# The norms of a two-layer decoder: square root and reciprocal in place of logarithm and exponential

## The chip, the core and the metric

The kernel runs on one core of a Trainium2 chip. The metric is the device time of one execution in microseconds, the median of several runs. A row of the profile gives one engine: PE is TensorE (PEld its weight loads), DVE is VectorE, ACT is ScalarE, POOL is GpSimd and SP is SyncE, which here only issues transfers.

## What is computed

A trunk of two decoder layers over 512 tokens of width 1024, all in float32. Each layer normalises twice, each time ahead of a block of work whose result is added to x:

```python
def rms_norm(t):
    tf = t.astype(jnp.float32)
    return (tf * lax.rsqrt(jnp.mean(tf * tf, axis=-1, keepdims=True) + EPS)).astype(t.dtype)

def adaln(t, shift, scale):
    return rms_norm(t) * (1 + scale[:, None, :]) + shift[:, None, :]
...
for layer in range(DEPTH):
    mod = cond @ w_mod[layer] + b_mod[layer]
    shift1, scale1, gate1, shift2, scale2, gate2 = jnp.split(mod, 6, axis=-1)
    h = adaln(x, shift1, scale1)
    y = gdn_mla_mixer(h, ...) if layer % 2 == 0 else rwkv7_time_mix(h, ...)
    x = x + gate1[:, None, :] * y
    h = adaln(x, shift2, scale2)
    x = x + gate2[:, None, :] * squared_relu_mlp(h, w_up[layer], w_down[layer])
```

So `adaln` runs four times. What matters here is the factor 1/sqrt(mean + eps), one number per token.

## The kernel before

The activations lie transposed: `xT` holds x as 8 tiles (KT = 8) of 128 features by 512 tokens, `hT` the normalised h in the same form. The program is written out by hand, one block of code per engine, and the engines meet at semaphores: `wait_ge` holds an engine until a semaphore has a value. Each engine works strictly in the order of its own block. There is no scheduler. `do(...)` issues an instruction and makes its engine wait until it is done; `do.tell(...)` does the same and lets its semaphore tell other engines too.

The four norms carry the index `idx` 0 to 3. Number 0 stands ahead of the mixer of layer 0, 1 ahead of its MLP, 2 ahead of the mixer of layer 1, 3 ahead of its MLP. All four are calls of the same two functions, both named `norm`: one in the block of ScalarE (line 1615), one in that of VectorE (line 1111). One norm goes like this:

- ScalarE loads an activation table ahead of time (line 1616) and squares the 8 tiles of x (line 1625), two buffers in turn. TensorE multiplies each by a matrix of ones, which sums over the features and spreads the sum over all 128 partitions of one PSUM bank (`norm_sums`).
- VectorE waits for `rstd_ready` and makes 8 products x * scale * rs (line 1115), 128x512 each. ScalarE adds the shift to each, as it comes (line 1631), and tells `h_ready`, for which TensorE and others wait.

The rest of the program makes no use of `rs[:, 0]` as these norms leave it, and the helper `rsqrt` also serves the per-head norms, which stay as they are.

Around norm 0 two more things matter. VectorE first finishes the modulation vector (`mod_finish`, lines 1105 to 1109) and then starts the products; after them it clears a buffer (line 1140) and works through blocks of the modulation weights (lines 1119 to 1122) that GpSimd fetches into a ring of two buffers, one fetch for each block that VectorE has finished. Then comes a small chain for the decay gates that goes from VectorE (lines 1150, 1151) to ScalarE (lines 1637 to 1640: exponential, logarithm, tanh, each from another table set) and back to VectorE (lines 1153 to 1157), and TensorE waits for it before `spread_gates`. After norm 2, VectorE mixes neighbouring tokens (lines 1518 to 1526), TensorE makes four low-rank products from the mixes, and ScalarE takes three of them through tanh and one through a copy (line 1863).

Of the kernel before, what the change touches and what calls it, by code (L numbers as in the profile page):

```python
# [15 lines left out]
ACT = mybir.ActivationFunctionType  # L16
# [4 lines left out]
D = 1024  # L21
# [24 lines left out]
LATE_FILLS = {1: [2] * 14, 2: [3, 3, 3, 3, 2, 2, 0, 1, 1, 1, 0, 0, 2, 2], 3: [2] * 14}  # L46
LATE_PREPS = {2: [0, 0, 0, 0, 0, 0, 1, 0, 0, 0, 0, 1, 0, 0], 3: [0, 0, 1, 0, 1, 0, 0, 1, 0, 1, 0, 0, 0, 0],
              4: [0] * 14}
LN_TABLE = "natural_log"

RING2_PAD = 459
LAYER0_REST, EARLY_BLOCKS = 16, 7
# [27 lines left out]
def build(nc, I, out):  # L80
    with ExitStack() as ctx:
        def sb(name, shape, dt=F32):
            return ctx.enter_context(nc.sbuf_tensor(name, shape, dt))

        def sem(name):
            return ctx.enter_context(nc.semaphore(name))

        PS = ctx.enter_context(nc.psum_tensor("PS", [P, 8, S], F32))
        cst = sb("cst", [P, NCONST])  # L90

        def cc(name):
            at, n = CONST_COLS[name]
            return cst[:, at:at + n]
# [3 lines left out]
        eps6, eps12, epsgn = (cc("eps")[:, j:j + 1] for j in range(3))  # L98
# [28 lines left out]
        rs = sb("rs", [P, 2, S])  # L127
# [82 lines left out]
        def place(at, *shape):  # L210
# [51 lines left out]
        sq_ready, sq_used, rstd_ready, h_ready = (  # L262
            sem("sq_ready"), sem("sq_used"), sem("rstd_ready"), sem("h_ready"))
# [768 lines left out]
        def _(dve):  # L1032
            do = Steps(dve, vec)
# [77 lines left out]
            def norm(idx):  # L1111
                half = idx % 2
                dve.wait_ge(rstd_ready, idx + 1)
                for k in range(KT):
                    do.tell(stt(hT[:, k], xT[:, k], modT[:, SCALE[half] + k:SCALE[half] + k + 1], rs[:, 0],  # L1115
                                ALU.mult, ALU.mult), hx_ready, idx * KT + k + 1)
# [20 lines left out]

            mod_finish(0, 0, 0, 16)
            norm(0)
            do.tell(dve.memset(cb[:], 0.0), cb_zeroed, 1)  # L1140
            dve.wait_ge(trig_ready, 1)
# [366 lines left out]
            mod_finish(0, 2, 16 + 2 * EARLY_BLOCKS, 48, at=5)  # L1508
            weight_sums(0)
            norm(1)  # L1510
            hooks = {v: (lambda b=b: late_block(b, 4 if b == 15 else None)) for b, v in enumerate(MOD_UNITS)}
            hooks[UNITS - 2] = lambda: mod_finish(1, 3, 0, 32)
            mlp(0, hooks)
            norm(2)

# [85 lines left out]
        def _(act):  # L1602
            do = Steps(act, act_)
            fn = act.activation
# [6 lines left out]
            def rsqrt(o, ps, scale, eps, sem_, value):  # L1611
                do(fn(o, ps, ACT.Ln, scale=scale, bias=eps))
                do.tell(fn(o, o, ACT.Exp, scale=-0.5), sem_, value)  # L1613

            def norm(idx):
                act.preload_act_table_set(LN_TABLE)
                for k in range(KT):
                    j = DOWN_TILES[k] if idx == 2 else k
                    if idx == 2:
                        act.wait_ge(x_done, k + 1)  # L1620
                    elif idx:
                        act.wait_ge(tile_taken, 4 + (8 if idx == 3 else 0) + k + 1)
                    if k >= 2:
                        act.wait_ge(sq_used, idx * KT + k - 1)
                    do.tell(fn(sq[:, k % 2], xT[:, j], ACT.Square), sq_ready, idx * KT + k + 1)  # L1625
                act.wait_ge(sq_used, idx * KT + KT)
                rsqrt(rs[:, 0], PS[:, 7 if idx else 6, :], 1.0 / D, eps6, rstd_ready, idx + 1)
                for k in range(KT):
                    act.wait_ge(hx_ready, idx * KT + k + 1)
                    at = SHIFT[idx % 2] + k  # L1630
                    do.tell(fn(hT[:, k], hT[:, k], ACT.Identity, bias=modT[:, at:at + 1]), h_ready, idx * KT + k + 1)  # L1631

            act.wait_ge(ang_ready, 1)
            do.tell(fn(tabq[C:P], tabq[C:P], ACT.Sin), trig_ready, 1)
            norm(0)
            act.wait_ge(rows_e, 1)
            do(fn(rE, rE, ACT.Exp))
# [13 lines left out]
            def first_half(m, base, rw, count, copies, prepare, settle, afterwards):  # L1651
# [3 lines left out]
                if 1 <= m <= count:  # L1655
                    act.preload_act_table_set(LN_TABLE)
                    settle(m - 1)
# [50 lines left out]
            def gdn_prepare(i):  # L1708
# [9 lines left out]
                for j, x in enumerate((qf, kf)):  # L1718
                    act.wait_ge(lat_taken, i * 3 + j + 1)
                    do.tell(fn(sq[:, j], x, ACT.Square), head_sq, i * 2 + j + 1)  # L1720
                act.preload_act_table_set(LN_TABLE)
                act.wait_ge(head_ss, i + 1)
# [23 lines left out]
            def norm_latents():  # L1746
# [4 lines left out]
                for j, x in enumerate((dq[:, 0], dq[:, 1], dkv)):  # L1751
                    do.tell(fn(lsq[:, j], x, ACT.Square), lat_sq, j + 1)
                act.preload_act_table_set(LN_TABLE)
                act.wait_ge(lat_out, 5)
# [17 lines left out]
            def square_heads(g):  # L1772
                act.preload_act_table_set(LN_TABLE)
                for h in range(g * 4, g * 4 + 4):
                    act.wait_ge(hq_out, h + 1)
                    if h >= 2:
                        act.wait_ge(hqs_out, h - 1)
                        act.wait_ge(kss_out, h - 1)
                    do.tell(fn(sqq[h % 2][0:QK], PS[0:QK, 3 if h % 2 else 6, :], ACT.Square), hq_sq, h + 1)  # L1779
                    act.wait_ge(hk_out, h + 1)  # L1780
                    kn = PS[0:C, 4 if h > 4 and h % 2 else 7, :]
                    do.tell(fn(sqk[h % 2][0:C], kn, ACT.Square), hk_sq, h + 1)
                    do.tell(fn(kT[h][0:C], kn, ACT.Copy, scale=hgains[0:C, 1:2]), kn_taken, h + 1)
                    if h % 4:
                        key_scale(h - 1)
                key_scale(g * 4 + 3)
                part = slice(g * 16, (g + 1) * 16)
                do.tell(fn(rqt[:, part], PS[:, 2, part], ACT.Ln, scale=1.0 / QK, bias=eps6), rq_ln, g + 1)
                do.tell(fn(rqt[:, part], rqt[:, part], ACT.Exp, scale=-0.5), rq_exp, g + 1)
                for h in range(g * 4, g * 4 + 4):  # L1790
                    do.tell(fn(rk[:, h % 4], rk[:, h % 4], ACT.Exp, scale=-0.5), k_rs, h + 1)
# [49 lines left out]
            def mlp(layer):  # L1841
                for v in range(UNITS):
# [7 lines left out]
                    for j, (x, step, tile_, t) in enumerate(((c11, 1, v, 0), (c21, 4, v + 16, 0), (c22, 6, v + 16, 1),  # L1850
# [3 lines left out]
                        do.tell(fn(hid[:, tile_, t * 256:(t + 1) * 256], x, ACT.Square), hid_ready, n + j + 1)  # L1854

            norm(1)
            mlp(0)
            norm(2)

# [16 lines left out]
            def rwkv_prepare(i):  # L1877
# [9 lines left out]
                do.tell(fn(zf[n % 3], PS[:, 4, :], ACT.Copy), proj_act, 20 + i * 6 + 6)  # L1887
                act.preload_act_table_set(LN_TABLE)
                act.wait_ge(head_ss, 4 + i * 2 + 1)
# [113 lines left out]
```

## Time and profile before

| what | value |
|---|---|
| median of 3 runs | 2179.68 us (2176.84 to 2181.72) |
| the profiled execution, its own time | 2182.18 us |
| its span, first to last instruction | 2180.1 us |
| TensorE busy | 1956.9 us (90%) |
| VectorE busy | 1242.8 us (57%) |
| ScalarE busy | 516.8 us (24%) |
| mean granted TensorE clock | 0.938 of full speed |

The span leaves out 2.1 us around the instructions. Busy shares are means over very different stages; what an instruction is worth depends on whether another engine was waiting for it at that point, which the chain of waits and the timeline tell.

### The profile page before, as it was taken

Reading aid. Unit: us, or ns where it says so; the run is one execution under the profiler, and the core shown is the slowest. Engines: PE = TensorE matmul, PEld = TensorE weight load, DVE = VectorE, ACT = ScalarE, POOL = GpSimd, SP = SyncE. Lnnn points to the kernel's source line nnn. Section 1 sums busy time; section 2 is a strip of 40 time slices with the busy share of each in tenths; the row PEclk is TensorE's granted clock in tenths of the full one; section 3 lists DMA queues with packets and bytes.
Section 4 is the critical chain, followed back from the end, with each engine's and each line's share of the span. In section 5 each row is a group of like instructions: output and inputs, shape, how many; then the busy total and the mean of one; then the engine's idle time right before and its main releaser. Section 6 shows DMA issues by size and latency. Waiting matters only on the chain.

```text
span 2180.1 us, 38461 instructions
## 1 busy us (share of the span) xinstructions
PE 1956.9 (90%) x16253; PEld 1371.4 (63%) x16253; DVE 1242.8 (57%) x2202; ACT 516.8 (24%) x897; POOL 37.3 (2%) x48
## 2 busy tenths in 40 slices
PE   1988977977898999999779999999986889999998
PEld 1335645534446888888525666666665358888887
DVE  6665626325665888766373445545554564546663
ACT  1332123344303232000202222322331033330000
POOL 0000000000010000000000000000000100000000
PEclk7889988987999999999889999999987899999999
DMA  6431000001062555332101101001100513232322
GB/s 224 148 116 40 21 33 2 26 0 39 22 229 59 175 173 169 101 93 81 54 10 52 34 24 34 24 26 29 43 2 2 207 44 97 78 97 78 97 78 78
DMA packets 216707, 160.16 MB, mean 73 GB/s; under 512 B 11992, under 2 KB 205019, under 8 KB 216412
## 3 DMA queue, kind: packets, MB, share of 16 engines
q1 hardware_dynamic: 205660, 115.80, 17.9%
q0 software_dynamic: 10880, 41.95, 5.4%
q8 instruction: 128, 2.10, 0.4%
q14 instruction: 39, 0.32, 0.1%
HBM read 155.62 MB, written 2.10 MB: 72 GB/s over the span
## 4 chain that ended last, share of the span: by engine, by line
PE 76%; DVE 14%; ACT 6%; DMA 2%; issue 2%; SPq 0%; DVEq 0%; ACTq 0%
PE PS L502 76%; DMA arena<-in_w_mod_dram 2%; DVE arena L1526 2%; DVE arena L1121 1%; DVE arena L1065 1%; ACT hT L1631 1%; DVE arena L1169 1%; ACT arena L1811 1%; ACT arena L1825 1%; DVE arena L1182 0%; ACT L1613 0%; DVE hT L1115 0%; DVE soft L1361 0%; SPq L387 0%; DMA arena<-in_w_in_dram 0%
## 5 line engine op out<-in xcount | busy, mean ns | idle before, releaser
L502 PE MATMUL PS<-arena 64*64 64x64 f32 (+4 forms) x12472 | 1226.9, 282 | 115.7 <-DVE arena L1182 23.4
L502 PEld LDWEIGHTS PS<-arena 64*64 64x64 f32 (+1 forms) x12472 | 886.4, 152 | 481.2 <-issue 299.4
L502 PE MATMUL PS<-hT,arena 128*128 128x256 f32 (+2 forms) x1888 | 552.0, 447 | 29.1 <-ACT hT L1631 15.0
L502 PEld LDWEIGHTS PS<-hT,arena 128*128 128x128 f32 (+1 forms) x1888 | 355.8, 191 | 178.0 <-issue 116.2
L1446 DVE TENSOR_TENSOR arena<-arena,PS 128x256 f32<-128x256 f32 x280 | 117.8, 421 | 139.3 <-PE PS L502 134.1
L1121 DVE SCALAR_TENSOR_TENSOR arena<-arena,cond 128x256 f32<-128x256 f32 x240 | 116.3, 485 | 8.6
L502 PE MATMUL PS<-sq,cst 128*128 128x512 f32 x152 | 85.3, 676 | 36.1 <-ACT sq L1625 30.5
L1853 ACT ACTIVATE arena<-arena 128x256 f32<-128x256 f32 x128 | 53.3, 416 | 256.1 <-DVE arena L1446 255.9
L1839 ACT ACTIVATE arena<-PS 128x256 f32<-128x256 f32 x40 | 15.4, 384 | 387.9 <-PE PS L502 387.9
L1413 DVE TENSOR_TENSOR arena<-arena 128x512 f32<-128x512 f32 x64 | 44.3, 692 | 94.6 <-PE PS L502 88.4
L1182 DVE SCALAR_TENSOR_TENSOR arena<-arena,PS 128x64 f32<-128x64 f32 x84 | 23.5, 280 | 109.4 <-PE PS L502 108.1
L1169 DVE TENSOR_TENSOR arena<-PS,cst 128x512 f32<-128x512 f32 x60 | 41.5, 692 | 59.7 <-PE PS L502 58.7
L502 PEld LDWEIGHTS PS<-sq,cst 128*128 128x128 f32 x152 | 26.9, 205 | 67.0 <-ACT sq L1625 47.1
L1625 ACT ACTIVATE sq<-xT 128x512 f32<-128x512 f32 x32 | 20.1, 629 | 154.5 <-PE PS L502 114.7
L1854 ACT ACTIVATE arena<-arena 128x256 f32<-128x256 f32 x128 | 53.3, 416 | 4.0
L1175 DVE TENSOR_TENSOR arena<-arena,PS 128x512 f32<-128x512 f32 x60 | 41.2, 687 | 17.0 <-PE PS L502 16.5
L1173 DVE TENSOR_TENSOR arena<-arena,PS 128x512 f32<-128x512 f32 x48 | 33.0, 687 | 24.0 <-PE PS L502 23.2
L502 PEld LDWEIGHTS PS<-cst,arena 64*64 64x64 f32 x1280 | 39.3, 135 | 10.7 <-issue 6.1
L1416 DVE TENSOR_TENSOR arena<-arena 128x512 f32<-128x512 f32 x64 | 44.3, 693 | 2.2
L1415 DVE TENSOR_TENSOR arena<-arena 128x512 f32<-128x512 f32 x64 | 44.3, 692 | 2.2
L1414 DVE TENSOR_TENSOR arena<-arena 128x512 f32<-128x512 f32 x64 | 44.3, 692 | 2.2
L502 PEld LDWEIGHTS PS<-ones,arena 128*128 128x128 f32 (+1 forms) x256 | 37.9, 235 | 11.8 <-ACT arena L1779 7.4
(236 smaller groups left out, 1267.8 us busy)
## 6 DMA issues: line engine op xcount, KB each, us to landing
arena<-in_w_mod_dram POOLq DMA_DIRECT2D x40, 1024.0 KB, 7.2
arena<-in_w_up_dram SPq DMA_DIRECT2D x128, 256.0 KB, 4.1
arena<-in_w_down_dram SPq DMA_DIRECT2D x128, 256.0 KB, 3.6
arena<-in_w_mod_dram SPq DMA_DIRECT2D x8, 1024.0 KB, 5.0
arena<-in_w_in_dram SPq DMA_DIRECT2D x16, 512.0 KB, 3.8
arena<-in_w_out_dram SPq DMA_DIRECT2D x4, 1024.0 KB, 6.1
arena<-in_rwkv_w_r_dram SPq DMA_DIRECT2D x8, 512.0 KB, 3.9
arena<-in_rwkv_w_k_dram SPq DMA_DIRECT2D x8, 512.0 KB, 4.0
```

What stands on the lines that cost most here:

```text
L502: return pe.matmul(o, l, r, start=first, stop=last)
L1121: do(stt(o, w[:, k], cond[:, k:k + 1], o, ALU.mult, ALU.add))
L1169: do.tell(tt(Pst, bank(1), over_chunks(level(lv)), ALU.mult), ps_ready, q)
L1175: do.tell(tt(XTs, XTs, bank(3), ALU.add), xt_ready, t0 + lv)
L1413: do.tell(tt(o[:, 0], w[:, 1, 0], w[:, 1, 1], ALU.add), sums_ready, 4 * u + 1)
L1414: do.tell(tt(o[:, 1], o[:, 0], w[:, 0, 0], ALU.subtract), sums_ready, 4 * u + 2)
L1415: do.tell(tt(o[:, 2], w[:, 0, 0], w[:, 1, 0], ALU.subtract), sums_ready, 4 * u + 3)
L1416: do.tell(tt(o[:, 3], w[:, 0, 1], o[:, 1], ALU.subtract), sums_ready, 4 * u + 4)
L1446: do.tell(tt(o, a, PS[:, bank, 0:256], ALU.add), prod_taken, n + step)
L1526: do.tell(stt(x[:, k], xx[:, k], col, hT[:, k], ALU.mult, ALU.add), xmix_ready, q * KT + k + 1)
L1853: do(fn(x, x, ACT.Relu))
L1854: do.tell(fn(hid[:, tile_, t * 256:(t + 1) * 256], x, ACT.Square), hid_ready, n + j + 1)
```

## The change

```diff
-LN_TABLE = "natural_log"
+LN_TABLE, ROOT_TABLE = "natural_log", "sqrt_and_others"
...
             def norm(idx):
                 half = idx % 2
                 dve.wait_ge(rstd_ready, idx + 1)
+                do(dve.reciprocal(rs[:, 0], rs[:, 0]))
                 for k in range(KT):
...
             def norm(idx):
-                act.preload_act_table_set(LN_TABLE)
+                act.preload_act_table_set(ROOT_TABLE)
                 for k in range(KT):
...
                 act.wait_ge(sq_used, idx * KT + KT)
-                rsqrt(rs[:, 0], PS[:, 7 if idx else 6, :], 1.0 / D, eps6, rstd_ready, idx + 1)
+                do.tell(fn(rs[:, 0], PS[:, 7 if idx else 6, :], ACT.Sqrt, scale=1.0 / D, bias=eps6), rstd_ready, idx + 1)
```

The logarithm of a norm becomes a square root of the same size; the table load and the exponential behind it are gone; VectorE takes the reciprocal of `rs` in place, 128x512, before its 8 products. The change is described as one of the three later norms. The functions that it touches serve all four, though, and the instructions of norm 0 change with the others.

In the changed text every line from 1114 on has a number higher by one. The order of the instructions moves at three places. First ScalarE from the squares of norm 0 to the gate chain (`rs` is the factor, `hT` the normalised tiles, `arena` the gate rows). Before:

```order
L1625 ACTIVATE sq<-xT 128x512 [waits sq_used,sq_ready] x6
L1612 ACTIVATE rs<-PS,cst 128x512 [waits sq_used,sq_ready]
L1613 ACT_TABLE_LOAD
L1613 ACTIVATE rs<-rs 128x512 [waits act_steps]
L1631 ACTIVATE hT<-hT,modT 128x512 [waits hx_ready,rstd_ready]
L1631 ACTIVATE hT<-hT,modT 128x512 [waits hx_ready,h_ready] x7
L1637 ACTIVATE arena<-arena 8x512 [waits rows_e,h_ready]
L1638 ACTIVATE small<-small 8x1 [waits act_steps]
L1639 ACT_TABLE_LOAD
```

And in the changed kernel:

```order
L1626 ACTIVATE sq<-xT 128x512 [waits sq_used,sq_ready] x6
L1628 ACTIVATE rs<-PS,cst 128x512 [waits sq_used,sq_ready]
L1632 ACTIVATE hT<-hT,modT 128x512 [waits hx_ready,rstd_ready]
L1632 ACTIVATE hT<-hT,modT 128x512 [waits hx_ready,h_ready] x7
L1638 ACT_TABLE_LOAD [waits rows_e]
L1638 ACTIVATE arena<-arena 8x512 [waits h_ready]
L1639 ACTIVATE small<-small 8x1 [waits act_steps]
L1640 ACT_TABLE_LOAD
```

A table load and an activation leave the norm, and a table load has come in front of the gates' exponential, behind the wait for VectorE's rows (`rows_e`).

Second, VectorE at norm 0, between the modulation vector and the cleared buffer, before:

```order
L1108 TENSOR_SCALAR modT<-modT 128x8 [waits vec_steps]
L1109 COPY cond_t<-cond 128x8 [waits vec_steps]
L1115 SCALAR_TENSOR_TENSOR hT<-xT,modT,rs 128x512 [waits rstd_ready,mod_ready]
L1115 SCALAR_TENSOR_TENSOR hT<-xT,modT,rs 128x512 [waits hx_ready] x7
L1140 MEMSET arena 128x1545 [waits hx_ready]
```

And in the changed kernel:

```order
L1108 TENSOR_SCALAR modT<-modT 128x8 [waits vec_steps]
L1109 COPY cond_t<-cond 128x8 [waits vec_steps]
L1114 RECIPROCAL rs<-rs 128x512 [waits rstd_ready,mod_ready]
L1116 SCALAR_TENSOR_TENSOR hT<-xT,modT,rs 128x512 [waits vec_steps]
L1116 SCALAR_TENSOR_TENSOR hT<-xT,modT,rs 128x512 [waits hx_ready] x7
L1141 MEMSET arena 128x1545 [waits hx_ready]
```

The reciprocal stands in front of the first product; the same single row is new at each of the other three norms.

Third, ScalarE behind norm 2, where line 1863 takes the low-rank products, before:

```order
L1631 ACTIVATE hT<-hT,modT 128x512 [waits hx_ready,h_ready] x7
L1863 ACTIVATE arena<-PS 64x512 [waits lora_out,h_ready]
L1863 ACTIVATE arena<-PS 64x512 [waits lora_out,lora_ready]
L1863 ACTIVATE arena<-PS 128x512 [waits lora_out,lora_ready]
L1863 ACTIVATE arena<-PS 32x512 [waits lora_out,proj_vec]
```

And in the changed kernel:

```order
L1632 ACTIVATE hT<-hT,modT 128x512 [waits hx_ready,h_ready] x7
L1864 ACT_TABLE_LOAD [waits lora_out]
L1864 ACTIVATE arena<-PS 64x512 [waits h_ready]
L1864 ACTIVATE arena<-PS 64x512 [waits lora_out,lora_ready]
L1864 ACTIVATE arena<-PS 128x512 [waits lora_out,lora_ready]
L1864 ACTIVATE arena<-PS 32x512 [waits lora_out,proj_vec]
```

One table load is new there, again behind a wait. Norms 1 and 3 lose their second load and gain none. TensorE's order is unchanged.

## Rows read from the trace of the kernel before

**Rows 1.** The page: the span, and the chain that ended last, by engine.

```profile
span 2180.1 us, 38461 instructions
...
PE 76%; DVE 14%; ACT 6%; DMA 2%; issue 2%; SPq 0%; DVEq 0%; ACTq 0%
```

**Rows 2.** Timeline, norm 1: start, duration, engine, line, operation, [idle before <- releaser].

```profile
657.41 0.69 ACT L1612 ACTIVATE rs<-PS,cst 128x512 f32<-128x512 f32 x1 [1.27 <-PE PS L502]
658.11 1.28 ACT L1613 ACT_TABLE_LOAD   x1
659.41 0.63 ACT L1613 ACTIVATE rs<-rs 128x512 f32<-128x512 f32 x1
660.14 6.26 DVE L1115 SCALAR_TENSOR_TENSOR hT<-xT,modT,rs 128x512 f32<-128x512 f32 x8 [8.76 <-ACT rs L1613]
```

**Rows 3.** Timeline, first products of norms 2 and 3.

```profile
1078.59 6.26 DVE L1115 SCALAR_TENSOR_TENSOR hT<-xT,modT,rs 128x512 f32<-128x512 f32 x8 [9.27 <-ACT rs L1613]
...
1772.42 6.26 DVE L1115 SCALAR_TENSOR_TENSOR hT<-xT,modT,rs 128x512 f32<-128x512 f32 x8 [8.33 <-ACT rs L1613]
```

**Rows 4.** Timeline, norm 0, ScalarE and VectorE.

```profile
68.26 0.63 ACT L1613 ACTIVATE rs<-rs 128x512 f32<-128x512 f32 x1
70.85 0.17 DVE L1105 TENSOR_TENSOR modT<-PS,bmodT 128x16 f32<-128x16 f32 x1 [9.79 <-PE PS L502]
...
71.47 6.26 DVE L1115 SCALAR_TENSOR_TENSOR hT<-xT,modT,rs 128x512 f32<-128x512 f32 x8
```

**Rows 5.** Chain that ended last, in order of time, behind norm 0: start, duration, what.

```profile
84.84 5.97 DMA arena<-in_w_mod_dram
...
95.71 0.69 DVE arena L1151
96.44 0.04 issue
96.48 0.64 ACT arena L1637
...
104.77 6.25 PE PS L502 x12
```

**Rows 6.** Timeline, TensorE at the gate rows.

```profile
104.77 6.24 PE L502 MATMUL PS<-arena,cst 8*128 8x512 f32 x12 [0.80 <-DVE arena L1157]
```

**Rows 7.** Timeline, ScalarE at the low-rank products behind norm 2.

```profile
1101.32 0.59 ACT L1863 ACTIVATE arena<-PS 64x512 f32<-64x512 f32 x1 [15.65 <-PE PS L502]
1108.18 0.59 ACT L1863 ACTIVATE arena<-PS 64x512 f32<-64x512 f32 x1 [6.28 <-PE PS L502]
```

**Rows 8.** Groups by shape, VectorE, one or two elements: count | busy us, mean ns.

```profile
L1370 DVE RECIPROCAL soft<-soft 128x1 f32<-128x1 f32 x16 | 2.6, 164 | 7.1 <-ACT arena L1811 7.0
L1363 DVE SCALAR_TENSOR_TENSOR soft<-soft,rqs 128x1 f32<-128x1 f32 x16 | 2.5, 158 | 0.5
...
L1370 DVE RECIPROCAL soft<-soft 128x2 f32<-128x2 f32 x8 | 1.3, 165 | 0.5 <-DVE soft L1363 0.3
L1363 DVE SCALAR_TENSOR_TENSOR soft<-soft,rqs 128x2 f32<-128x2 f32 x8 | 1.3, 160 | 0.3
```

**Rows 9.** Groups by shape, VectorE, wide tiles.

```profile
L1416 DVE TENSOR_TENSOR arena<-arena 128x512 f32<-128x512 f32 x64 | 44.3, 693 | 2.2
...
L1482 DVE TENSOR_TENSOR arena<-arena 128x256 f32<-128x256 f32 x32 | 13.6, 425 | 20.2 <-ACT arena L1854 19.7
...
L1553 DVE TENSOR_TENSOR_SCAN arena<-cst,arena 128x512 f32<-128x512 f32 x8 | 9.8, 1224 | 0.3
...
L1373 DVE TENSOR_SCALAR arena<-arena,soft 128x512 f32<-128x512 f32 x8 | 3.9, 486 | 0.3
```

**Rows 10.** Windows: us, busy of PE, PEld, DVE, ACT, POOL, PEclk, DMA share, GB/s.

```profile
112.00:118.00 6.00, 3.78 (x4) 1.16 (x4) 3.50 (x8) 4.40 (x8) 0.88 (x1) 0.50 0.86 294
118.00:123.00 5.00, 4.74 (x6) 2.16 (x7) 4.62 (x11) 0.72 (x2) 0.88 (x1) 0.51 0.40 130
```

## Prediction

> **What bounds the kernel now.** I read the page first. TensorE carries most of the chain that ended last, but a fifth of it lies on VectorE and ScalarE [rows 1]. Whether the edited instructions are in that fifth has to be read norm by norm, from the timeline and the chain in order of time.
>
> At norm 1 the answer is plain [rows 2]: the logarithm ends at 658.10, the table load follows at once, then the exponential, and the first product starts at 660.14 after an idle time of 8.76 us that the exponential ended. The reader should see that VectorE had nothing else to do and that everything behind it hangs on this row. Norms 2 and 3 show the same: VectorE idle for 9.27 and 8.33 us, released by line 1613 [rows 3]. At these three norms the factor is on the path in full.
>
> Norm 0 is different [rows 4]. The exponential starts at 68.26 and is over by 68.89, while the products start only at 71.47, because VectorE has to finish the modulation vector, which TensorE releases at 70.85. So 2.6 us of slack lie behind the exponential there, and shortening ScalarE's part brings nothing. Anything put in front of the products on VectorE is added whole.
>
> **The change, term by term.** Let R be the duration of a reciprocal over 128x512.
>
> Norms 1 to 3: the square root replaces the logarithm, same shape, same PSUM source, same bias column, so I price it at the same 0.69 us. From the end of the logarithm to the first product 2.04 us pass [rows 2]: load 1.28, exponential 0.63, and the rest hops. Afterwards there stand one hop from ScalarE to VectorE, the same 0.10 us as between 660.04 and 660.14, then R, then 0.03 us from one VectorE instruction to the next (6.26 us for eight products of 0.75 us leaves that much). Each norm changes by R + 0.13 - 2.04 = R - 1.91. Three of them: 3R - 5.73.
>
> Norm 0: plus R + 0.03, nothing back.
>
> The new table load before the gates' exponential. Its wait for VectorE's row comes first in the new order, so the load starts only when that row is there and cannot use the long idle time in front of it. In the chain VectorE's line 1151 releases ScalarE's 1637 at 96.48, and that stretch leads on to TensorE at 104.77 [rows 5], where TensorE had waited 0.80 us for VectorE [rows 6]. So 1.28 us more lie on the path. TensorE's own start shifts with the products of norm 0, so its 0.80 us of idle time are no cover. The shift of norm 0 itself reaches this point too: the block fetch that the chain passes through (5.97 us from 84.84) starts when VectorE has used a block, and moves with it [rows 5].
>
> The new load behind norm 2 costs nothing. It lands in front of the activation at 1101.32, and the next one starts only at 1108.18 after 6.28 us of idle time [rows 7]; a load of 1.28 us fits in there, and TensorE and VectorE go on with the mixes meanwhile. If that cover were gone, it would be 1.28 us.
>
> Sum: 4R - 5.73 + 0.03 + 1.28 = 4R - 4.42.
>
> **R, the one unknown.** The trace has no wide reciprocal, only small ones. One element takes 164 ns and two take 165, against 158 and 160 for another operation in the same place [rows 8]. So the second element adds 1 ns, what it adds elsewhere. Wide tiles give the ordinary pace: 693 ns for 512 elements, 425 for 256, hence 1.05 ns per element [rows 9]. Low bound: the pace of a single-source operation, 0.49 us; then the sum is -2.5 us. The nearest row with the second element's slope is the ordinary one, so I take R = 0.69, and the sum is 2.76 - 4.42 = -1.7 us. Next bound up: the scan, the slowest VectorE operation of this shape here, at 1.22 us [rows 9], sum +0.5. High bound: eight passes per element at 1.05 ns, 4.30 us, plus the 0.16 us of a small one, 4.46; sum +13.4. Two elements prove less than 512: an operation that handles a pair or a small group at a time would show the same two rows.
>
> **A rule on the table load.** The load is on the path for 1.31 us, from 658.10 to the exponential's start at 659.41 [rows 2]. The Trainium skill, ScalarE: Activation LUTs, section "What ACT_TABLE_LOAD costs", gives 1.28 us for the load and another 1.38 us of drain for every switch of set. By that, three loads gone from the path and one added would be worth 2.8 us more, and the sum would be -4.4 us. The load's duration agrees; the drain does not show in this trace, so the sum stays as it is.
>
> **From the sum to a time.** The profiled execution took 2182.18 us, so the changed kernel in its place would take 2180.5. That execution lies 2.5 us above the median of the runs, 2179.68; measured against the median the forecast is 2179.68 - 1.7 = 2178.0 us. About 0.2% (4.4 us) is what a measurement of this kernel can tell from no change.
>
> **Rivals.**
>
> A. *The wide reciprocal iterates, element by element.* This is the one that ends on the other side. R is then 4.46 us and takes the place of the removed load and exponential at norms 1 to 3: 2.55 us longer each instead of shorter, and 4.49 us at norm 0, with the load: +13.4 us, 2193.1 us. It decides from R = 2.2 us on, where 4R - 4.42 reaches 4.4. Against it: the second element at 1 ns [rows 8]. For it: the reciprocal is the one operation there whose first element costs more than its neighbour, 6 ns, and that nothing wide was ever measured. The Trainium skill, VectorE: DVE Perf Modes, section "First, the fixed hardware budget", states that the reciprocal is an iterative divide with a repeat count of 8. No row here shows eight passes per element; the small rows speak against it. Chance 0.25.
>
> B. *It iterates, but on two elements at a time*, which the two small rows would not show. R = 256 pairs by eight passes by 1.05 ns, 2.15 us, plus 0.16: 2.31 us. Sum +4.8 us, 2184.5 us, just over the bound; a pass or two less or a little noise puts it under. Chance 0.22, of which I give 0.12 to slower.
>
> C. *The pace of the scan*, two passes per element: +0.5 us, 2180.2 us. Chance 0.05.
>
> D. *The additions at norm 0 are hidden after all.* If the fetch at 84.84 or TensorE's projections bounded that stretch, only 3R - 5.73 would be left, -3.7 us with R = 0.69 and -4.3 with 0.49; with a little luck of the clock that is faster by more than 0.2%. Against it: the chain passes through VectorE on both sides of the fetch. Chance 0.02.
>
> The clock of TensorE is no case of its own but widens each. Behind the gate stretch it runs at half its speed (0.50 and 0.51, 1.2 GHz) from 112 to 123 [rows 10]. It stops there for ScalarE's copies, and a stop at 104.77 that is longer by 1.3 us, or stops at the norms that are shorter, can move the edges of such stretches. In the second window TensorE is busy for 4.74 us, and at full clock the same passes would take half. So one edge is worth up to about 2.4 us either way.
>
> That the change does less than it says is ruled out by the instructions: square root and reciprocal stand at all four norms, and two loads come back where three on the path, and one off it, went.
>
> **The numbers.** Likeliest, with 0.46: R at ordinary pace, 2178.0 us, and its own range 2175 to 2181 us from the 0.49 us bound, the clock and the spread of the runs. Faster by over 0.2%: 0.02 (D). Within 0.2%: 0.46 + 0.05 (C) + 0.10 (the part of B) = 0.61. Slower by over 0.2%: 0.25 (A) + 0.12 (B) = 0.37. The range has to reach from the low end of the forecast to A, since A alone holds more than 2 in 10: 2174 to 2194 us.
>
> **What would show each step.** RECIPROCAL 128x512, four times, with its duration: 0.69 us if I am right, 2.3 or 4.5 us for B or A. At norms 1 to 3 the first product is released by the reciprocal, 0.82 us after the square root ends instead of 2.04. At norm 0 the products start 0.7 us later behind the modulation vector. A load at line 1638 of 1.28 us ahead of the gates' exponential, and TensorE at the gate rows released about 2.0 us later than 104.77. A load at line 1864 with TensorE's products at 1130.51 moved only by what came before. I would be wrong if R is above 2.2 us, if the shift of norm 0 does not arrive at the gate rows, or if the square root is not 0.69 us.

## The result

The changed kernel takes 2190.48 us in the median of 7 runs (2189.39 to 2197.67), against 2179.68 us before (2176.84 to 2186.21, 7 runs). The ratio is 1.0055 with a 95% interval of 1.0037 to 1.0073, so it is slower by 12 us (8 to 16). The forecast was 2178.0 us and no measurable change. The time lies inside the range of 2174 to 2194 us, but the direction is wrong, and the range reached that high only for rival A, which is not what happened.

### The profile after

The page of the changed kernel, its span and the chain that ended last by engine, which answer to [rows 1]:

```profile
span 2187.8 us, 38459 instructions
...
PE 77%; DVE 13%; ACT 5%; DMA 2%; issue 2%; SPq 0%; DVEq 0%; ACTq 0%
```

The profiled execution took 2189.85 us. Its span is 7.7 us longer than that of before. The shares say nothing about the cause; the four new instructions do. The source view of line 1114 of the changed kernel (minimum, median and maximum in ns, then first and last start in us):

```profile
L1114 DVE RECIPROCAL rs<-rs x4: 3352/3353/3354, 69.9 to 1776.2; 128x512 f32<-128x512 f32 x4
its engine sat idle before it (us, times) until:
  ACT rs L1628: 21.1, 3
```

This is R: 3.353 us, all four within 2 ns, where the forecast had 0.69. In front of three of the four VectorE had sat idle until the square root was there, as the forecast said; the fourth, at norm 0, stands behind the modulation vector. Timeline of the changed kernel at norm 3, which answers to [rows 2, 3]:

```profile
1775.39 0.69 ACT L1628 ACTIVATE rs<-PS,cst 128x512 f32<-128x512 f32 x1 [1.28 <-PE PS L502]
1776.18 3.35 DVE L1114 RECIPROCAL rs<-rs 128x512 f32<-128x512 f32 x1 [6.37 <-ACT rs L1628]
1779.57 6.26 DVE L1116 SCALAR_TENSOR_TENSOR hT<-xT,modT,rs 128x512 f32<-128x512 f32 x8
```

The square root takes 0.69 us, like the logarithm. From its end (1776.08) to the first product 3.49 us pass, against 2.04 before: 1.45 us more, and R - 1.91 = 1.44. At norms 1 and 2 the same way takes 3.49 and 3.48 us. The formula of the forecast holds, its R does not.

Norm 0 and the gate chain, timeline of the changed kernel, which answer to [rows 4 to 6]:

```profile
69.28 0.17 DVE L1105 TENSOR_TENSOR modT<-PS,bmodT 128x16 f32<-128x16 f32 x1 [8.14 <-PE PS L502]
...
69.90 3.35 DVE L1114 RECIPROCAL rs<-rs 128x512 f32<-128x512 f32 x1
73.28 6.26 DVE L1116 SCALAR_TENSOR_TENSOR hT<-xT,modT,rs 128x512 f32<-128x512 f32 x8
...
98.36 1.28 ACT L1638 ACT_TABLE_LOAD   x1 [17.99 <-DVE arena L1152]
...
99.65 0.63 ACT L1638 ACTIVATE arena<-arena 8x512 f32<-8x512 f32 x1
...
107.94 10.36 PE L502 MATMUL PS<-arena,cst 8*128 8x512 f32 x12 [2.19 <-DVE arena L1158]
```

Three things are to be seen. The products start 3.38 us behind the point where VectorE is free for them. The new table load sits behind 17.99 us of idle time and uses none of it. And TensorE's 12 passes at the gate rows, 6.24 us before, take 10.36: it had stopped for 2.19 us in front of them, not 0.80. The window views over the passes (us; busy of PE, PEld, DVE, ACT, POOL; granted clock; DMA share; GB/s) give the clock, before and then in the changed kernel:

```profile
104.00:112.00 8.00, 6.24 (x12) 2.23 (x12) 7.43 (x17) 0.86 (x2) 0.88 (x1) 0.83 0.38 104
...
107.00:119.00 12.00, 10.36 (x12) 3.62 (x12) 9.04 (x20) 0.60 (x1) 1.76 (x2) 0.55 0.51 153
```

The clock is 0.55 of full in the changed kernel, almost all at 1.2 GHz, and was 0.83 before. What made it fall so early is taken up below; the longer stop alone does not decide it.

That the load lies on the path can be read without the clock: from the first product of norm 0 to the gate rows 33.30 us pass before (71.47 to 104.77) and 34.66 in the changed kernel (73.28 to 107.94), 1.36 us more for a load of 1.28. The other traces agree: 34.3 to 34.7 us in the three further kernels with this load on the way, 33.3 to 33.5 in the four others without it in which TensorE still waits here.

Behind norm 2, where the other new load stands [rows 7]:

```profile
1112.60 1.28 ACT L1864 ACT_TABLE_LOAD   x1 [16.96 <-PE PS L502]
1113.89 0.59 ACT L1864 ACTIVATE arena<-PS 64x512 f32<-64x512 f32 x1
1119.48 0.59 ACT L1864 ACTIVATE arena<-PS 64x512 f32<-64x512 f32 x1 [5.00 <-PE PS L502]
```

The idle time in front of the second activation shrinks from 6.28 to 5.00 us, by just the load. TensorE's products behind the mixes (in the timelines of TensorE 1130.51 before, 1140.77 after) moved by 10.26 us, the first product of norm 2 by 9.96, so about 0.3 us of the load may get through. It is covered, as forecast.

Where the time went, by the starts of four rows in both profiled executions:

| point | before | after | shift | sum of the terms with R = 3.353 |
|---|---|---|---|---|
| first product, norm 0 | 71.47 | 73.28 | +1.81 | +3.38 |
| gate rows on TensorE | 104.77 | 107.94 | +3.17 | +4.66 |
| first product, norm 1 | 660.14 | 666.78 | +6.64 | +6.10 |
| first product, norm 2 | 1078.59 | 1088.55 | +9.96 | +7.54 |
| first product, norm 3 | 1772.42 | 1779.57 | +7.15 | +8.98 |

The terms give the size of each point within 2.5 us. The first row is short because TensorE released VectorE at 69.28 instead of 70.85. That differs between executions and is not the change's doing: the two probes below, which run the instructions of before up to their last few, have 69.12 and 70.89. Between norms 2 and 3 the shift shrinks again; more on that below.

### The profile page after: what moved, and what is told of

It reads as the page before. It is cut to its first block, busy times and chain, and to the rows that moved or that the text cites. A ratio compares the mean times of both kernels' runs of the same rounds, so it can differ in the third digit from the quotient of the medians.

```text
span 2187.8 us, 38459 instructions
## 1 busy us (share of the span) xinstructions
PE 1958.8 (90%) x16253; PEld 1371.4 (63%) x16253; DVE 1256.5 (57%) x2206; ACT 511.6 (23%) x891; POOL 37.3 (2%) x48
## 4 chain that ended last, share of the span: by engine, by line
PE 77%; DVE 13%; ACT 5%; DMA 2%; issue 2%; SPq 0%; DVEq 0%; ACTq 0%
PE PS L502 77%; DMA arena<-in_w_mod_dram 2%; DVE arena L1122 1%; DVE arena L1065 1%; ACT hT L1632 1%; DVE arena L1170 1%; ACT arena L1812 1%; DVE rs L1114 1%; ACT arena L1826 1%; DVE arena L1183 0%; DVE hT L1116 0%; DVE soft L1362 0%; SPq L387 0%; DMA arena<-in_w_in_dram 0%; DVE arena L1249 0%
## 5 line engine op out<-in xcount | busy, mean ns | idle before, releaser
L1187 DVE TENSOR_TENSOR arena<-arena,PS 128x64 f32<-128x64 f32 x84 | 18.6, 221 | 45.2 <-PE PS L502 43.2
```

## The experiments

**How the reciprocal's time grows.** The kernel before, with reciprocals of many widths behind VectorE's last instruction.

```diff
             mlp(1, {})
+            for n in (1, 2, 3, 4, 5, 6, 7, 8, 9, 12, 16, 32, 64, 128, 256, 511, 512):
+                do(dve.reciprocal(sq[:, 0, 0:n], rs[:, 0, 0:n]))
```

> The kernel before, with 17 reciprocals at the end of VectorE's block: widths 1 to 9, 12, 16, 32, 64, 128, 256, 511 and 512 of 128 partitions, output unused. Theory per element: the wide one at 3.353 us is 512 steps of about 6.2 ns on top of the small one's 0.16 us, and the slope is hidden only below some width; then 256 gives about 1.76 us, 128 about 0.96 us, and even and odd widths lie on one line. Theory of pairs: two elements at a time at about 12.5 ns, so 1 and 2 take the same (164, 165 ns), 3 and 4 the same and about 12 ns more, 5 and 6 again; 511 would equal 512. Theory of groups of eight: flat from 1 to 8 and then a step of about 50 ns at 9. Theory of two speeds: a few elements at 1 ns each, as long as a queue takes them up, then a bend, after which each costs over 6 ns. The reading is where between 2 and 512 the slope changes.

Groups by shape of that kernel (count, busy us, mean ns, idle before):

```profile
L1600 DVE RECIPROCAL sq<-rs 128x512 f32<-128x512 f32 x1 | 3.4, 3353 | 0.0
L1600 DVE RECIPROCAL sq<-rs 128x511 f32<-128x511 f32 x1 | 3.4, 3351 | 0.0
...
L1600 DVE RECIPROCAL sq<-rs 128x256 f32<-128x256 f32 x1 | 1.8, 1753 | 0.0
L1600 DVE RECIPROCAL sq<-rs 128x128 f32<-128x128 f32 x1 | 1.0, 953 | 0.0
...
L1600 DVE RECIPROCAL sq<-rs 128x8 f32<-128x8 f32 x1 | 0.2, 204 | 0.0
L1600 DVE RECIPROCAL sq<-rs 128x7 f32<-128x7 f32 x1 | 0.2, 202 | 0.0
L1600 DVE RECIPROCAL sq<-rs 128x5 f32<-128x5 f32 x1 | 0.2, 191 | 0.0
L1600 DVE RECIPROCAL sq<-rs 128x6 f32<-128x6 f32 x1 | 0.2, 191 | 0.0
L1600 DVE RECIPROCAL sq<-rs 128x4 f32<-128x4 f32 x1 | 0.2, 178 | 0.0
L1600 DVE RECIPROCAL sq<-rs 128x3 f32<-128x3 f32 x1 | 0.2, 176 | 0.0
L1600 DVE RECIPROCAL sq<-rs 128x2 f32<-128x2 f32 x1 | 0.2, 166 | 0.0
L1600 DVE RECIPROCAL sq<-rs 128x1 f32<-128x1 f32 x1 | 0.2, 164 | 0.0
```

The times come in pairs: 1 and 2 elements take 164 and 166 ns, 3 and 4 take 176 and 178, 5 and 6 take 191 both, 7 and 8 take 202 and 204. From 256 to 512 elements 1600 ns are added for 128 pairs, 12.5 ns a pair, which is about 12 steps of the 1.05 ns that an element costs elsewhere [rows 9]. The theory of pairs holds; the theories of one line, of groups of eight and of a queue that fills fall. The two widths in the trace of before [rows 8] were the two members of one pair.

**What makes the pair.** My theory was that the pairs come from two read ports on one source, which PSUM should take away. A multiplication by a constant is there for comparison, as a single-source operation that should be slower from PSUM.

```diff
             mlp(1, {})
+            for n in (1, 2, 4, 8, 64, 512):
+                do(dve.reciprocal(sq[:, 0, 0:n], PS[:, 7, 0:n]))
+            do(dve.reciprocal(sq[0:1, 0, :], rs[0:1, 0, :]))
+            do(dve.reciprocal(sq[:, 0, 0:128], rs[:, 0, 0:512:4]))
+            do(ts(sq[:, 0], rs[:, 0], 1.0, None, ALU.mult))
+            do(ts(sq[:, 0], PS[:, 7], 1.0, None, ALU.mult))
```

> The kernel before, with reciprocals at the end of VectorE's block whose source lies in PSUM (widths 1, 2, 4, 8, 64, 512), one over a single partition by 512 in SBUF, one over 128 columns with a stride of 4, and for comparison a multiplication by 1 over 128x512 from SBUF and from PSUM. Theory: the pairs come from two read ports working on one source, as for the single-source operations whose wide form runs at half the time per element; PSUM gives one port only, so there each element costs 12.5 ns by itself: 2 takes about 12 ns more than 1, and 512 takes about 6.5 us. Rival: the pair is a matter of the divider alone, and 512 from PSUM takes 3.35 us like the other. Both: one partition by 512 takes 3.35 us, 128 strided columns 0.95 us.

Groups by shape of that kernel:

```profile
L1600 DVE RECIPROCAL sq<-PS 128x512 f32<-128x512 f32 x1 | 3.4, 3358 | 0.0
L1601 DVE RECIPROCAL sq<-rs 1x512 f32<-1x512 f32 x1 | 3.3, 3341 | 0.0
...
L1602 DVE RECIPROCAL sq<-rs 128x128 f32<-128x128 f32 x1 | 1.0, 953 | 0.0
...
L1604 DVE TENSOR_SCALAR sq<-PS 128x512 f32<-128x512 f32 x1 | 0.7, 691 | 0.0
...
L1603 DVE TENSOR_SCALAR sq<-rs 128x512 f32<-128x512 f32 x1 | 0.4, 428 | 0.0
```

From PSUM the reciprocal takes 3.358 us, from SBUF 3.353. The multiplication in the same kernel shows the difference that the theory needed: 691 ns from PSUM, 428 from SBUF. So my theory of the two read ports falls. The rival, that the pair belongs to the divider, is what is left; nothing here shows it directly. One partition takes as long as 128 (3.341 and 3.353 us), so a reciprocal costs by its columns; 128 strided columns took 953 ns, as long as 128 dense ones.

**The later three norms alone.** This is what the change was described as.

```diff
-                do(dve.reciprocal(rs[:, 0], rs[:, 0]))
+                if idx:
+                    do(dve.reciprocal(rs[:, 0], rs[:, 0]))
...
-                act.preload_act_table_set(ROOT_TABLE)
+                act.preload_act_table_set(ROOT_TABLE if idx else LN_TABLE)
...
-                do.tell(fn(rs[:, 0], PS[:, 7 if idx else 6, :], ACT.Sqrt, scale=1.0 / D, bias=eps6), rstd_ready, idx + 1)
+                if idx:
+                    do.tell(fn(rs[:, 0], PS[:, 7 if idx else 6, :], ACT.Sqrt, scale=1.0 / D, bias=eps6), rstd_ready, idx + 1)
+                else:
+                    rsqrt(rs[:, 0], PS[:, 7 if idx else 6, :], 1.0 / D, eps6, rstd_ready, idx + 1)
```

> Square root and reciprocal at norms 1 to 3 only; norm 0 keeps logarithm and exponential. Theory of the terms (with R measured as 3.353 us): each of the three costs R - 1.91 = 1.44 us, together +4.3 us over before, 2184.0 us; gates' exponential without a load in front, TensorE at the gate rows at 104.8 as before. Rival, the clock at the gate rows holds much of the loss: then this kernel gets the loss of norm 0 back in full, 8 us or more of the 10.8, and comes out within 3 us of before. Rival, the later norms lose more than their terms since longer stops of TensorE lower its clock behind them: +6 to +8 us, 2186 to 2188 us.

2181.92 us, against 2179.94 before; ratio 1.0014 (1.0005 to 1.0023), or +3.1 us (1.1 to 5.0). The +4.3 us of the terms lie inside, the second rival's 6 to 8 outside. The first rival, a clock at the gate rows that holds much of the loss, asked for a time within 3 us of before; the interval leaves that open too. TensorE's stop at the gate rows is 0.88 us again and its 12 passes take 6.28, in the one execution that was profiled.

**Norm 0 alone.** The same edit with `idx == 0`.

> Square root and reciprocal at norm 0 only. Theory of the terms: R + 0.03 + 1.28 = +4.7 us, 2184.4 us. Rival, the clock: in the trace of the changed kernel the 12 passes at the gate rows took 10.36 us instead of 6.24, at half the clock nearly all the way, since TensorE had stopped 2.19 us instead of 0.80 in front of them; that 4.1 us come on top, less the 1.6 us by which the norm's sums were faster: +7 to +9 us, 2187 to 2189 us. Rival, hidden: under +2 us.

2186.54 us; ratio 1.0028 (1.0017 to 1.0038), or +6.1 us (3.7 to 8.3). The terms' +4.7 lie inside, and so does the lower part of the clock's 7 to 9. In the trace the 12 passes are slow, as in the changed kernel:

```profile
71.44 3.35 DVE L1115 RECIPROCAL rs<-rs 128x512 f32<-128x512 f32 x1
74.83 6.26 DVE L1117 SCALAR_TENSOR_TENSOR hT<-xT,modT,rs 128x512 f32<-128x512 f32 x8
...
109.17 10.07 PE L502 MATMUL PS<-arena,cst 8*128 8x512 f32 x12 [1.89 <-DVE arena L1159]
```

So by these estimates one norm, the first, costs about twice what the other three cost together, since it gets nothing back; the intervals (3.7 to 8.3 and 1.1 to 5.0) overlap. The two parts sum to 9.2 us, next to the 12 (8 to 16) of the whole.

**Everything but the reciprocal.** This kernel leaves out the scaling: its factor is 1, and nothing is normalised. Whether the other numbers in it change the time of their own was not tested.

```diff
-                do(dve.reciprocal(rs[:, 0], rs[:, 0]))
...
-                do.tell(fn(rs[:, 0], PS[:, 7 if idx else 6, :], ACT.Sqrt, scale=1.0 / D, bias=eps6), rstd_ready, idx + 1)
+                do.tell(fn(rs[:, 0], PS[:, 7 if idx else 6, :], ACT.Sqrt, scale=0.0, bias=one), rstd_ready, idx + 1)
```

> The changed kernel without its four reciprocals; the square root is taken with scale 0 and bias 1, so the factor is 1 and nothing is normalised (part left out: the norms' scaling). Theory of the terms: four times R + 0.03 = 13.5 us less than the changed kernel, so -4.4 us against before, 2175.3 us: the exchange of tables alone gains. Rival, the reciprocal overlaps with something and only part of its 13.4 us is on the path: then at or above before, 2179 us or more. Rival, the clock: the 4.1 us at the gate rows stay or go with the stop of TensorE there; with the reciprocal gone the stop keeps the load's 1.28 us, so they may stay, and the time would be 2178 to 2180 us.

2175.10 us; ratio 0.9976 (0.9966 to 0.9987), or -5.2 us (-7.4 to -2.8). The -4.4 us of the terms lie inside. The exchange of logarithm, table load and exponential for a square root is a gain; what turns it round is the reciprocal, which lies on the path at all four places. The two rivals, at or above 2178 us, fall: by the medians, of two rounds, the reciprocals account for 15.4 us of difference, where the terms say 13.5.

**Norm 0's reciprocal in front of the modulation vector.**

```diff
+            dve.wait_ge(rstd_ready, 1)
+            do(dve.reciprocal(rs[:, 0], rs[:, 0]))
             mod_finish(0, 0, 0, 16)
             norm(0)
...
-                do(dve.reciprocal(rs[:, 0], rs[:, 0]))
+                if idx:
+                    do(dve.reciprocal(rs[:, 0], rs[:, 0]))
```

> The changed kernel with norm 0's reciprocal moved in front of the modulation vector, where VectorE idles for about 8 us. Theory of the terms: the reciprocal needs the square root, ready near 67 us, ends near 70.4 and is hidden for its length but for the part that sticks out behind TensorE's sums (between 0 and 1.5 us, by the clock of those sums); so 2 to 3.4 us less than the changed kernel, near 2188 us, and the reciprocals of norms 1 to 3 unchanged at 3.35 us. Rival, norm 0's reciprocal was not on the path: no change against the changed kernel, 2190.5 us. TensorE at the gate rows still stops for over 1.8 us, since the load is still there.

2186.60 us, 3.9 less than the changed kernel, whose runs were made in another round; ratio to before 1.0030 (1.0017 to 1.0042), against the changed kernel's 1.0055. Timeline of VectorE:

```profile
65.92 3.35 DVE L1141 RECIPROCAL rs<-rs 128x512 f32<-128x512 f32 x1 [4.97 <-ACT rs L1631]
69.30 0.17 DVE L1105 TENSOR_TENSOR modT<-PS,bmodT 128x16 f32<-128x16 f32 x1
```

Line 1105 starts at 69.30 without having waited for TensorE, and the first product follows 0.62 us behind it, at 69.92, as in the kernel before (70.85 to 71.47); in the changed kernel 4.00 us lay between. Most of the reciprocal has gone into the idle time: TensorE was done at 68.50, so about 0.7 us of it stick out. The measured gain is a little above the 2 to 3.4 us of the terms, and the intervals of the two kernels overlap (1.0037 to 1.0042), so the time alone does not show it; the trace does.

**The exponential's table loaded early.**

```diff
             norm(0)
+            act.preload_act_table_set("exp_and_others")
             act.wait_ge(rows_e, 1)
```

> The changed kernel with the exponential's table loaded right behind norm 0, ahead of the wait for VectorE's rows. Theory of the terms: the load falls into 18 us of idle time and 1.28 us go from the path: 1.3 us less than the changed kernel. Rival, the clock: the stop of TensorE in front of the gate rows falls back to about 0.9 us, the 12 passes there take 6.2 us again instead of 10.4, and the kernel gains 4 to 5.5 us, 2185 to 2186.5 us. The reading is both the time and the 12 passes in the trace.

Inconclusive in time: 2189.53 us (2183.79 to 2192.94), ratio 1.0048 (1.0034 to 1.0063); neither 1.3 nor 4 us of gain can be told from none. The trace shows the load gone from the path, and that the rival was wrong about the stop:

```profile
80.71 1.28 ACT L1637 ACT_TABLE_LOAD   x1
98.63 0.63 ACT L1639 ACTIVATE arena<-arena 8x512 f32<-8x512 f32 x1 [16.64 <-DVE arena L1152]
...
106.92 8.64 PE L502 MATMUL PS<-arena,cst 8*128 8x512 f32 x12 [2.35 <-DVE arena L1158]
```

The load now runs at 80.71, right behind norm 0, and from the first product of norm 0 (73.61) to the gate rows 33.31 us pass, as before. TensorE still stops for 2.35 us, since how long it has to wait also depends on how fast its own projections ran in front: it was through with them 30.96 us behind the first product, in the changed kernel 32.47.

Over all the profiled executions this is the stop at the gate rows, the time of the 12 passes behind it, and the time from the gate rows to norm 1's first product:

| kernel | stop of TensorE, us | 12 passes, us | to norm 1, us |
|---|---|---|---|
| joint table set everywhere (below) | none | 5.41 | not comparable |
| the same, tanh's set early (below) | none | 5.41 | not comparable |
| joint table set, norms (below) | none | 5.49 | 554.34 |
| probe of widths | 0.56 | 9.08 | 561.85 |
| before | 0.80 | 6.24 | 555.37 |
| probe with PSUM | 0.84 | 6.05 | 554.78 |
| later three norms alone | 0.88 | 6.28 | 555.90 |
| norm 0 alone | 1.89 | 10.07 | 558.18 |
| without reciprocal | 2.11 | 7.43 | 555.51 |
| changed kernel | 2.19 | 10.36 | 558.84 |
| early table load | 2.35 | 8.64 | 556.87 |
| early reciprocal | 2.69 | 8.58 | 557.47 |

The last column holds norm 1's own edit: 1.44 us more with a reciprocal there, 1.91 less without one, 1.31 less with the joint set. The two kernels at the top have more edits in that stretch.

All five executions with a stop of 1.9 us or longer have slow passes, 7.4 to 10.4 us; of the seven with a shorter one or none, six have 5.4 to 6.3. The seventh is the counterexample. The probe of widths runs the instructions of before up to its last ones, stopped for 0.56 us only, and still took 9.08:

```profile
103.07 9.08 PE L502 MATMUL PS<-arena,cst 8*128 8x512 f32 x12 [0.56 <-DVE arena L1157]
```

So slow passes need no longer stop, and one execution of the same instructions can differ there from another by nearly as much as the changed kernel does from before. Nor do they arrive in full further on. The changed kernel needs 3.47 us more than before from the gate rows to norm 1, of which 1.44 are norm 1's reciprocal; with the table loaded early, where the passes were 2.4 us longer, it is 1.50 us more with the same 1.44; and the probe of widths needs 6.5 us more with no edit at all. What share of the 12 us the clock holds is open.

**A set that holds both functions.** The gain from the exchange was in the table load between logarithm and exponential. It can be had without a reciprocal.

```diff
-LN_TABLE = "natural_log"
+LN_TABLE, BOTH_TABLE = "natural_log", "natural_log_exp_and_others"
...
             def norm(idx):
-                act.preload_act_table_set(LN_TABLE)
+                act.preload_act_table_set(BOTH_TABLE)
```

> The kernel before, its four norms with a table set that holds logarithm and exponential both (the rest keeps its own sets). Theory: at norms 1 to 3 the load between the two goes, 1.31 us each, nothing else changes there; at the gates the load in front of the logarithm goes as well, 1.28 us; the new load in front of the tanh behind norm 2 is covered: -5.2 us against before, 2174.7 us. Rival, a drain of 1.38 us is tied to every switch of set, as a page of the notes has it: then -10 us, 2169.6 us. Rival, the clock: at the gate rows TensorE's stop shrinks to nothing and the stretch at half clock behind it with it: up to 2.5 us more gain.

2172.26 us against 2178.76; ratio 0.9968 (0.9956 to 0.9980), or -7.0 us (-9.6 to -4.4). The -5.2 us lie inside, the -10 of the drain just outside. The rival of the clock, up to 2.5 us more gain, lies inside as well: TensorE's stop is gone here, and the time cannot tell the two apart. On the drain the timeline decides:

```profile
654.30 0.69 ACT L1612 ACTIVATE rs<-PS,cst 128x512 f32<-128x512 f32 x1 [1.28 <-PE PS L502]
655.02 0.63 ACT L1613 ACTIVATE rs<-rs 128x512 f32<-128x512 f32 x1
655.75 6.26 DVE L1115 SCALAR_TENSOR_TENSOR hT<-xT,modT,rs 128x512 f32<-128x512 f32 x8 [7.97 <-ACT rs L1613]
```

Without the load the exponential starts 0.03 us behind the logarithm (654.99 to 655.02), with it 1.31 us [rows 2]. What goes is the load's 1.28 us and no more. The 1.38 us of drain that the Trainium skill, ScalarE: Activation LUTs, section "What ACT_TABLE_LOAD costs", adds to each switch do not appear at these places.

**The same set everywhere.**

```diff
-LN_TABLE = "natural_log"
+LN_TABLE = "natural_log_exp_and_others"
```

2159.44 us (2155.24 to 2159.93); ratio 0.9905 (0.9890 to 0.9919), or -20.7 us (-24.0 to -17.6). That is more than my 8 to 17 us, and the rival's 5 falls. The 13 loads of this kind in the chain of before, at 1.31 us each, make 17.0, and I had allowed for some of it to be taken back by the tanh's loads. The chains tell that nothing was: the chain that ended last holds 18 table loads before and 3 here (lines 1616, 1634, 1656), and none of those that stand in front of a tanh (lines 1640, 1714, 1863, 1881). Fifteen fewer, two of which are still in the program but off the chain, make 19.7 us at 1.31 each, inside the interval. It is the fastest kernel so far, and the edit is one name. ScalarE is busy for 489.7 us instead of 516.8, 27.1 us less, which is the 21 loads of 1.28 us.

**The tanh's set ahead of its wait**, on top of the last.

```diff
             def gdn_prepare(i):
...
+                act.preload_act_table_set("exp_and_others")
                 act.wait_ge(proj_out, i * 4 + 8)
...
             def rwkv_prepare(i):
...
+                act.preload_act_table_set("exp_and_others")
                 act.wait_ge(low_out, i * 3 + 4)
```

> The kernel with the joint table set everywhere, and the tanh's set loaded ahead of the wait for TensorE's product in the preparation of each pair of heads, 12 places. Theory: these loads stood behind a wait, in idle time of 5 to 10 us, and moving them in front of it hides them; where they were on the path that is 1.3 us each, so 3 to 9 us less than without, 2151 to 2157 us. Rival: they were off the path, or ScalarE's order only shifts the load onto something else that waits: no change, 2159.4 us.

2158.03 us; ratio 0.9899 (0.9882 to 0.9916). The two intervals lie almost wholly over each other, so there is no gain to be shown, and my 2151 to 2157 us were missed. The rival, that these loads were off the path, is right: none of them is in the chain of the kernel without this edit.

## Why the prediction was wrong

- **The failed step is R.** "The nearest row with the second element's slope is the ordinary one, so I take R = 0.69", says the prediction. It is 3.353 us. Put into the sum of the forecast, 4R - 4.42 gives +9.0 us and 2188.7 us; measured are +12 us (8 to 16) and 2190.48 us. No other term has to be changed to come inside the interval. What the other 3 us are, if they are more than noise, is open.
- **The slope was read from one step.** Between one and two elements the trace showed 1 ns. The text itself named what this could not exclude, an operation that works in pairs, and rival B was that case. Its mechanism is what the widths show. Its size was off: eight steps a pair gave R = 2.31 us and 2184.5 us, and the measured 12.5 ns are about twelve steps of 1.05 ns. The chance that I gave it, 0.22, was too low for something that two rows could not tell from the favoured case.
- **Rival A**, each element by itself, is excluded by the widths; the time it gave (2193.1 us) was nearer to the truth than the forecast, by luck: it counts eight passes for each element, 4.46 us, where about twelve steps for each two make 3.353. Rivals C and D are excluded by R and by norm 0 alone.
- **The three later norms**: each was to change by R - 1.91, and does: 1.45 us at norm 3, +3.1 us (1.1 to 5.0) for the three together, against 4.3. Right.
- **Norm 0**: the addition lies on the path in full, as forecast (3.38 us in front of the first product); moving it to the idle time takes out all but 0.7. Right, and it is the dearest of the four.
- **The two new table loads**: one on the path (1.36 us), one covered but for about 0.3, both as forecast from the order of the instructions.
- **The square root** at 0.69 us: right.
- **The clock** was given as a margin of up to 2.4 us either way. At the gate rows the passes took 4.1 us more in the changed kernel, so one such stretch can be worth more than that. But the probe of widths shows nearly the same (9.08 us) with the instructions of before, so this is not shown to be a cost of the change.
- **The reference execution.** The profiled execution of before was a slow specimen, 2182.18 us. The way from norm 2's first product to norm 3's took 693.8 us in it. In the changed kernel it took 691.0, of which 1.4 belong to its reciprocal; in the two probes, which have the same instructions there, it took 691.3 and 691.2, and with norm 0 alone, where nothing in that stretch was edited, 690.7. That accounts for most of why the spans differ by only 7.7 us where the medians differ by 10.8, and for why the shift in the table shrinks between the last two points. It is not a gain of the change.

## What to carry to other kernels

A slope between one and two elements does not price 512: before an operation goes onto the path at a width that the trace does not hold, take it at three or four widths, or give the two readings that the small rows cannot tell apart about equal weight. A reciprocal on VectorE costs by its columns, 12.5 ns for two, and no less for one partition than for 128; over 512 columns it costs more than the table load and the exponential that it replaces. And before a table load is argued away by other arithmetic, see whether one set holds both functions: here that name alone was worth 20.7 us (17.6 to 24.0). Last, before a slow stretch in one trace is put down to a change, look for the same stretch in another execution of the old instructions.

## What the runs showed that was not expected

- The reciprocal works on two elements at a time, from SBUF (3.353 us over 128x512) and from PSUM (3.358 us) alike, while a multiplication by a constant in the same kernel needs 0.43 us from SBUF and 0.69 from PSUM.
- A table load that the tool chain puts in front of an activation stands behind that activation's wait, so 17.99 us of idle time did not hide 1.28 us of load; asked for by hand ahead of the wait, it ran at 80.71 and was hidden.
- Behind a stop of 1.9 us or longer the 12 passes at the gate rows were slow in all five traces (10.36 us at 0.55 of full clock in the changed kernel, 6.24 before), but in one trace of the old instructions they took 9.08 behind a stop of 0.56. The stop does not decide it alone; what does was not found.
